# Score products of eight more attention heads issued with the two softmax maps in alternation

## The edit

One constant goes from 8 to 16:

```diff
-TWO_MAPS = 8
+TWO_MAPS = 16
```

## What the kernel has to compute

```python
s = jnp.einsum('bhmqd,bhmkd->bhmqk', q_blk, kt)      # m = 0, 1: two maps, d = 64
s = jnp.where(mask, s, NEG_INF)
p = jax.nn.softmax(s, axis=-1)
a = p[:, :, 0] - lam * p[:, :, 1]
return jnp.einsum('bhqk,bhkv->bhqv', a, vt)          # 4 heads, blocks of 128 queries, causal
```

## Where the time went without the edit

| | |
|---|---|
| median of 3 runs | 1196.65 us |
| lowest and highest run | 1195.28 and 1202.7 us |
| the profiled execution | 1198.6 us |
| its span | 1196.9 us |
| mean granted clock of PE | 0.955 of full speed |
| busy share of the span: PE, DVE, ACT, POOL | 90%, 69%, 56%, 30% |

### Its profile

The page is one execution under the profiler, slowest core; times in us unless marked ns, Lnnn a source line. Parts: engine busy times, 40 slices in busy tenths (PEclk is TensorE's granted clock), DMA queues, the critical chain, the costliest instruction groups (busy, mean ns, idle before and its releaser), DMA issues.

```text
span 1196.9 us, 15247 instructions
## 1 busy us (share of the span) xinstructions
PE 1076.5 (90%) x5363; PEld 884.1 (74%) x5365; DVE 825.0 (69%) x799; ACT 667.0 (56%) x805; POOL 358.3 (30%) x448
## 2 busy tenths in 40 slices
PE   5999999977987899956999999999999999999930
PEld 3888888855875678844788888888888888888820
DVE  5412126666775444368789898898889898889816
ACT  5322122035775443214677878778877787787720
POOL 4028129950375343101112122222212221222200
PEclk8999999997999999977999999999999999999975
DMA  8311110030010100153799999999999999999639
GB/s 286 81 54 44 53 44 18 1 140 18 19 36 19 36 19 36 71 225 136 282 377 385 377 393 391 389 407 390 404 396 388 382 384 376 380 362 371 266 106 394
DMA packets 67612, 267.38 MB, mean 223 GB/s; under 512 B 16112, under 2 KB 16752, under 8 KB 50672
## 3 DMA queue, kind: packets, MB, share of 16 engines
q1 hardware_dynamic: 56624, 245.82, 53.5%
q0 software_dynamic: 9792, 16.80, 3.8%
q10 hardware_dynamic: 1152, 4.19, 0.9%
HBM read 259.96 MB, written 25.69 MB: 239 GB/s over the span
## 4 chain that ended last, share of the span: by engine, by line
PE 81%; DVE 5%; POOL 4%; DMA 4%; ACT 3%; issue 2%; SPq 0%; POOLq 0%; ACTq 0%; DVEq 0%
PE ps L1597 12%; PE ps L1599 12%; PE ps L1598 12%; PE ps L1772 10%; PE ps L1467 7%; PE ps L1777 5%; PE ps L1477 5%; PE ps L1479 5%; PE ps L1478 5%; PE ps L1592 2%; PE ps L1573 2%; PE ps L1558 2%; DMA yin<-expert_rows 2%; POOL rp L579 1%; POOL inv L541 1%
## 5 line engine op out<-in xcount | busy, mean ns | idle before, releaser
L727 ACT ACTIVATE ew_hi<-ew_raw 128x2048 fp32r<-128x2048 f32 x198 | 374.6, 1914 | 88.7 <-DMA ew_raw<-in_expert_w_up 53.1
L1376 DVE TENSOR_TENSOR ew_lo<-ew_raw,ew_hi 128x2048 fp32r<-128x2048 f32 x132 | 297.1, 2289 | 37.5 <-ACT ew_hi L727 36.8
L1597 PE MATMUL ps<-ew_hi,xT_hi 128*128 128x512 f32 x528 | 209.2, 396 | 2.3 <-DVE xT_lo L1393 1.3
L1599 PE MATMUL ps<-ew_hi,xT_lo 128*128 128x512 f32 x528 | 206.7, 391 | 0.0
L1598 PE MATMUL ps<-ew_lo,xT_hi 128*128 128x512 f32 x528 | 206.3, 391 | 0.0
L1383 DVE TENSOR_TENSOR ew_lo<-ew_raw,ew_hi 128x2048 fp32r<-128x2048 f32 x66 | 149.7, 2290 | 19.1 <-ACT ew_hi L727 18.6
L1477 PE MATMUL ps<-w_hi,hn_lo 128*128 128x512 f32 x320 | 126.0, 394 | 1.5 <-DVE w_lo L1058 1.5
L663 POOL COPY idx<-slots 128x1 int32 (+1 forms) x33 | 38.7, 1172 | 293.6 <-ACT y L727 293.6
L1479 PE MATMUL ps<-w_hi,hn_hi 128*128 128x512 f32 x320 | 125.5, 392 | 0.0
L1478 PE MATMUL ps<-w_lo,hn_hi 128*128 128x512 f32 x320 | 125.5, 392 | 0.0
L1597 PEld LDWEIGHTS ps<-ew_hi,xT_hi 128*128 128x128 f32 x528 | 99.7, 189 | 22.5 <-DVE xT_lo L1393 1.5
(11 more groups left out here) (261 smaller groups left out, 1828.9 us busy)
## 6 DMA issues: line engine op xcount, KB each, us to landing
ew_raw<-in_expert_w_gate SPq DMA_DIRECT2D x66, 1024.0 KB, 7.9
ew_raw<-in_expert_w_up SPq DMA_DIRECT2D x66, 1024.0 KB, 9.0
ew_raw<-in_expert_w_down SPq DMA_DIRECT2D x66, 1024.0 KB, 7.3
w_raw<-in_w_in SPq DMA_DIRECT2D x40, 256.0 KB, 2.7
yin<-expert_rows SPq DMA_DIRECT2D x8, 1024.0 KB, 12.2
xin<-in_x SPq DMA_DIRECT2D x8, 512.0 KB, 8.2
wo_raw<-in_w_out SPq DMA_DIRECT2D x1, 4096.0 KB, 13.0
h<-in_x SPq DMA_DIRECT2D x8, 512.0 KB, 3.4
```

The source lines that it names most:

```text
L727: return nc.scalar.activation(dst, src, ACT.Copy)
L1376: dve.tensor_tensor(ew_lo[:, c, :], ew_raw[:, c, :], ew_hi[:, c, :].bitcast(F32), ALU.subtract)\
L1597: pe.matmul(dst, hi, w_hi, start=first, stop=False)
L1599: return pe.matmul(dst, lo, w_hi, start=False, stop=last)
```

## Expected

PE, busy for all 38.49 us of the long heads, was taken as the bound, with ACT next at 29.52. 8.2 − 3.6 + 2.4 = 7.0 us gained gave 1189.6 us for the median, range 1183.5 to 1196.

## Measured

The edit saved 0.68% of the run time.

The changed kernel takes 1189.41 us (median of 8 runs, 1188.45 to 1191.87), the kernel before 1197.91 in the same series (1194.86 to 1202.7). The ratio is 0.9932, with a 95% interval of 0.9912 to 0.9951: between 5.9 and 10.5 us faster. The forecast was 1189.6, from 1183.5 to 1196, for a gain of 7.0 us; the medians here differ by 8.5.

What follows compares the result with a forecast made beforehand.

Steps and rivals of the forecast that it cites:

- The pairs: PE's scores, heads 8 to 15: both maps side by side, saving 5.4 us (6-block) and 5.1 (5-block), 10.4 us in all.
- ACT as the floor: Heads 8 to 16: ACT's same instructions take 29.52 us, more than PE's 28.1, so at most 9.0 us come out.
- 0.8 us for gaps: ACT's new order, heads 8 to 15: 0.1 us lost per step, between 0 and 1.6, leaving 8.2 us gained.
- POOL against DVE: Six steps with squares: POOL's wide multiplications hold DVE's mixings, costing 0.6 us each, 3.6 in all, between 0 and 8.4.
- The argument that the first to start wins: DVE's mixings beside POOL's wide pair: whichever engine starts first proceeds, a reason for taking the hold near its low end.
- The long heads in all: Head 8's scores to head 16's: 8.2 us gained less 3.6 us for DVE held by POOL; stretch 31 to 35 us.
- The step to the short heads: Stretch after head 16's scores: head 15's mixing comes earlier against POOL's work; 2.4 us gained, from 4.8 gained to 3.0 lost.
- The rest of the program starts earlier by the same.: After the step to the short heads: the rest follows in a chain and keeps that stretch's gain of 2.4 us.
- its slower rival: PE's new waits drop its clock to 1.2 GHz through the stretch; 17.7 us more, 1214.4 us; chance 0.03.
- The smooth case: POOL and DVE meet without harm and ACT is full: 9.0 + 4.8 = 13.8 us gained, 1182.9; chance 0.18.
- The case in which the lock eats the gain: Every mixing behind squares held 1.0 us, head 15's clash stays: 8.2 − 6.0 = 2.2 us gained, 1194.5; chance 0.21.
- The falling clock: PE's new waits bring its clock to the 1.2 GHz level, its 28.1 us becoming 56.2; 1214.4 us; chance 0.03.

Runs made afterwards that it cites:

- with the lock gone: Changed kernel with POOL's two wide multiplications after squares cut to one column in the first six calls; long heads 29.45 us, total not compared.
- The kernel before without POOL's wide work: Kernel before, with POOL's same six pairs of wide multiplications cut to one column; long heads 38.53 us, heads 16 to 19 12.41, total not compared.
- the run with the new order alone: Changed kernel with PE scoring heads 8 to 15 one map after the other as before, ACT and DVE in the new order; 1194.05 us, ratio 0.9957.
- the one whose output weights came late: Changed kernel with POOL's normalising in four pieces and each slice of the output weights' low part in eight; 1196.01 us, ratio 0.9976.
- the version in four pieces: Changed kernel with each wide multiplication of POOL's normalising in four pieces of 128 columns; 1184.55 us, ratio 0.9882, and again 1185.44, ratio 0.9896.
- PE's part alone: Kernel before with PE scoring heads 8 to 15 in pairs, ACT and DVE keeping the order of before; 1212.43 us, ratio 1.0115.
- the version of two pieces: Changed kernel with POOL's normalising in two pieces of 256 columns; 1189.20 us, ratio 0.9933.

## Afterwards

### Why the prediction was right or wrong

The time came within 0.2 us of the forecast, and that is in part luck: the kernel before took 1196.65 in the series from which the forecast was reckoned and 1197.91 in that of the result, and the gain is 8.5 us and not 7.0.

*The pairs.* As forecast for 6 blocks: 1.25 us against 1.24. For 5 blocks 1.25 against 1.17, within the end of 1.44. PE's need, read where nothing holds it, is 28.17 to 28.32 us; the forecast had 28.1.

*ACT as the floor.* The floor of 29.5 us came out, 29.45 with the lock gone, but not as it was worked out. ACT is busy for 28.00 of these us and not for 29.52, as fewer of its instructions fall into the stretch, 89 in place of 96; PE is busy for 28.32 and waits for ACT's exponentials for 1.0 in all. So neither is full, and the agreement in the number is in part luck. No 0.8 us for gaps came on top: 8.2 should have been 9.0.

The Trainium skill, page TensorEngine Tiling (Array Packing), section Performance Considerations, which the prediction weighed, says that the copy out of PSUM may become the bottleneck once the matmuls are tiled. The runs speak against it here: of ACT's 28.00 us, 28.00 − 23.92 = 4.08 are squares of finished pieces, and without them, with all of ACT's reading of PSUM left, PE is the bound, at 28.17 of 28.58 us.

*POOL against DVE.* The mechanism was right and the six mixings named are the ones that were held. The size was short: 4.27 us against 3.6, or 0.85 us in each of the five steps inside the stretch against 0.6 in each of six, since the mixing was held by the second of POOL's instructions in all five, about 1.1 us, and the product ahead of it by the first in some. The argument that the first to start wins did not help DVE. The forecast's reason for the low end, that a slower step would move the phase, also failed: the pair meets the mixing at the same point in five steps of eight. In four of the five the hold on the product lines the two up, as their ends above show. That the product falls into the first instruction again and again may be because POOL's pair starts from ACT's squares and ACT goes by the step; this was not tried.

The Trainium skill, page SBUF — State Buffer, section SBUF: two separate sides, says that whichever starts first keeps the shared port pair for the whole instruction. The traces agree on the whole instruction: 2.13 us against 1.02, and 1.08 beside POOL's short pieces. For an operation of DVE that waits while POOL goes from one instruction to the next, POOL won, at 319.11; what decides that was not tried.

*The long heads in all.* 38.49 − 33.72 = 4.77 against 8.2 − 3.6 = 4.6: the two errors, +0.8 and −0.7, nearly cancel, so that agreement is luck.

*The step to the short heads.* Mis-sized: 2.4 forecast, 4.28 measured, of 4.8 at stake. The half was taken for want of a row. The kernel before without POOL's wide work (12.41) shows that the clash, with the clock that fell behind it, accounts for almost all, and the run with the new order alone (12.42) that the order is enough to end most of it: head 15's mixing took 1.99 us there and 1.62 in the changed kernel, in place of 2.94, and in both the clock stayed at 1.00, where it had been 0.80.

*"The rest of the program starts earlier by the same."* This step failed. Heads 19 to 24 gave back 1.33 us. Windows of 2 us, after, show where:

```profile
364.00:366.00 2.00, 0.86 (x4) 0.51 (x4) 1.96 (x4) 0.00 (x0) 0.29 (x1) 0.85 0.00 0
366.00:368.00 2.00, 1.79 (x9) 1.73 (x8) 0.22 (x1) 1.91 (x8) 0.00 (x0) 0.50 0.04 8
```

Around head 20 PE waits for DVE, and here the clock then went to 0.50 and stayed there until 372. Before, PE did less in the like place, 0.51 of 2 us, and the clock held. So that row, which the prediction used against its slower rival, proved little. Whether the clock falls here differs among the runs with no plain pattern: 30.05 to 30.07 us in three of them, 30.54 to 32.66 in the others but the one whose output weights came late. Why it falls in one and not in another stays open. So whether the 1.33 belongs to the change is open as well, though it came again in the second trace of the changed kernel (31.67) and with the order alone (31.40).

*The rivals.* The smooth case needed the lock gone; the version in four pieces is close to that case, at 1184.55 and 1185.44, near its 1182.9. The case in which the lock eats the gain had the holds right (about 1.1 us each), but PE waits for only 0.7 us of one, 3.6 / 5, and head 15's clash did not stay at its size (1.62 us in place of 2.94). The falling clock happened with PE's part alone, whose waits were up to 2.7 us, not the 0.3 to 1.0 of the changed kernel.

### What to carry to other kernels

When the busiest engine is relieved, list what each of the others will meet in the new phase, not only how much each has to do: here the next bound was neither PE nor ACT but DVE's waiting for POOL, while the totals before showed DVE busy for only 27 of 38 us. An instruction that shuts out another engine can be cut into pieces where its engine has slack and the result is not urgent; the same cut on work that the next stage waits for cost 10 us. An order written by hand and the loop that relies on it are one change: here the order alone gave under half of the gain, and the loop alone a loss of 14 us.

### What the runs showed of the hardware that was not expected

- DVE's waiting is in its busy time: the same instructions counted 26.02 us without POOL's wide work and 32.68 with it.
- A one-column product is held like a wide one: 0.85 us for head 8, 0.23 for head 9, in the chain of the kernel after, and 2.34 beside a slice of the output weights in the version of two pieces.
- Cutting POOL's 128x512 multiplications into four made the four take 1.5 to 2.3 us together, against 1.04 and 1.29 whole, and gave PE 4.25 us back.
- In the steps of the changed kernel PE idles up to 1.0 us at a time with the clock at 1.00 throughout; with waits up to 2.7 us a step the mean fell to 0.76, in the one execution that was profiled.
